# A running merge of three attention groups, and wide matmuls for the values of the new tokens

**Profiler page.** How to read it: one execution, slowest core, us unless ns; L and a number is a source line. 1 busy time by engine, 2 the same in 40 slices (tenths; PEclk the granted TensorE clock), 3 DMA queues, 4 the chain that set the end, 5 groups by cost and what they waited for, 6 DMA issues and landing times.

```text
span 1548.2 us, 25710 instructions; the slowest of 8 cores (1525.4 to 1548.2 us)
## 1 busy us (share of the span) xinstructions
PE 1435.8 (93%) x8657; PEld 770.1 (50%) x8657; DVE 866.0 (56%) x1651; ACT 620.0 (40%) x1354; POOL 258.6 (17%) x287
## 2 busy tenths in 40 slices
PE   4799999898876999997999999999999999999997
PEld 2565555464543445554555555555455454454443
DVE  2654655563654466664534346555755645656776
ACT  3454555444653466665222225422122021121554
POOL 2400000000453455554100001100000000000010
PEclk9899999898886999998999999999999999999999
DMA  9685717798783511118722134798999999430211
GB/s 226 137 132 104 136 54 101 137 203 168 156 195 62 90 35 36 36 27 165 119 34 22 21 83 131 121 173 145 176 162 167 158 170 146 126 82 1 82 69 69
DMA packets 123233, 172.44 MB, mean 111 GB/s; under 512 B 28990, under 2 KB 94583, under 8 KB 122336
## 3 DMA queue, kind: packets, MB, share of 16 engines
q0 software_dynamic: 55200, 43.52, 23.0%
q1 hardware_dynamic: 66368, 83.28, 20.6%
q10 hardware_dynamic: 1536, 43.99, 13.2%
HBM read 184.95 MB, written 75.68 MB: 168 GB/s over the span
## 4 chain that ended last, share of the span: by engine, by line
PE 83%; DMA 6%; issue 3%; ACT 3%; DVE 3%; POOL 1%; SPq 1%; another core or an unknown queue 0%; DVEq 0%; ACTq 0%; POOLq 0%
PE psum L680 73%; PE psum L801 2%; DMA vp<-kvst 2%; PE psum L1141 1%; DMA wi<-w_in 1%; PE psum L933 1%; PE psum L903 1%; PE psum L944 1%; DMA smq<-vs 1%; DMA xt<-x 1%; DMA mscr<-md 1%; PE psum L1447 1%; SPq L231 1%; PE psum L1509 1%; ACT pr L922 0%
## 5 line engine op out<-in xcount | busy, mean ns | idle before, releaser
L680 PE MATMUL psum<-wm,rT 128*128 128x512 bf16 (+1 forms) x1088 | 241.1, 379 | 0.0
L680 PE MATMUL psum<-h2T,wm 128*128 128x411 bf16 (+1 forms) x1280 | 225.8, 339 | 0.0
L1801 DVE TENSOR_TENSOR xb<-psum,xb 128x512 f32<-128x512 f32 (+1 forms) x272 | 187.7, 690 | 42.0 <-PE psum L680 30.0
L680 PE MATMUL psum<-wr,hT 128*128 128x512 bf16 x768 | 187.4, 396 | 7.5 <-ACT gs L1300 3.1
L680 PEld LDWEIGHTS psum<-h2T,wm 128*128 128x128 bf16 x1280 | 124.6, 98 | 98.4 <-issue 2.0
L1787 DVE TENSOR_TENSOR rT<-psum,rl 128x411 bf16<-128x411 f32 (+1 forms) x160 | 93.6, 586 | 142.0 <-ACT rl L1785 141.8
L680 PEld LDWEIGHTS psum<-wm,rT 128*128 128x128 bf16 (+1 forms) x1088 | 104.3, 97 | 128.0 <-issue 4.3
L680 PE MATMUL psum<-hT,wi 128*128 128x512 bf16 x640 | 151.6, 383 | 4.5 <-DMA wi<-w_in 3.0
L1785 ACT ACTIVATE rl<-psum 128x411 f32<-128x411 f32 (+1 forms) x160 | 81.9, 512 | 141.1 <-PE psum L680 141.0
L680 PE MATMUL psum<-wi,hT 128*128 128x512 bf16 (+1 forms) x496 | 119.6, 389 | 7.8 <-DVE kvst L840 7.7
L680 PE MATMUL psum<-hT,t1w 128*128 128x411 bf16 (+1 forms) x640 | 120.5, 342 | 4.6 <-ACT sg L1658 4.6
(11 more groups left out here) (202 smaller groups left out, 1972.8 us busy)
## 6 DMA issues: line engine op xcount, KB each, us to landing
ks<-ck ACTq DMA_DIRECT2D x16, 1023.5 KB, 25.3
vs<-cv ACTq DMA_DIRECT2D x16, 1023.5 KB, 23.4
oscr<-ogs SPq DMA_DIRECT2D x32, 256.0 KB, 4.6
wm<-w_up POOLq DMA_DIRECT2D x8, 1024.0 KB, 31.3
wm<-w_dn POOLq DMA_DIRECT2D x8, 1024.0 KB, 45.3
y<-xb SPq DMA_DIRECT2D x16, 512.0 KB, 2.6
kt<-rk SPq DMA_DIRECT2D x17, 432.0 KB, 3.3
xr<-x SPq DMA_DIRECT2D x14, 512.0 KB, 4.0
```

The costliest lines, as they stand in the source:

```text
L680: ins = e.matmul(out, lhsT=l, rhs=r, start=(i == 0), stop=(i == n - 1))
L1801: dve.op(lambda e, b=b, xv=xv, rows=rows: e.tensor_tensor(out=xv, in0=ps[0:rows, b, :], in1=xv, op=ALU.add), reads=[bank_t[b], x1_t[t]], w ...
```

**Old kernel.**

| what | value |
|---|---|
| time, median of 3 runs | 1553.86 us (1549.68 to 1561.83) |
| profiled execution, its time | 1549.29 us |
| profiled execution, its span on the slowest core | 1548.2 us |
| TensorE (PE) busy | 1435.8 us, 93% |
| VectorE (DVE) busy | 866.0 us, 56% |
| ScalarE (ACT) busy | 620.0 us, 40% |
| GpSimd (POOL) busy | 258.6 us, 17% |
| share of the chain of waits that is TensorE | 83% |

**Reference program.**

```python
for g in range(ATT_GROUPS):
    ...
    if kv_cache is None:
        o, lse = dilated_attn_prompt(aq[:, :, g], ak[:, :, g], av[:, :, g], dil, nk, bias)
    else:
        o, lse, kb, vb = dilated_attn_sample(aq[:, :, g], ak[:, :, g], av[:, :, g],
                                             kv_cache[g][0], kv_cache[g][1], dil, nk, bias, ATT_WINDOWS[g])
    outs.append(o)
    lses.append(lse)
alpha = jax.nn.softmax(jnp.stack(lses, axis=0), axis=0)
att_out = jnp.sum(alpha[..., None] * jnp.stack(outs, axis=0), axis=0)
```

**Change tried.**

- Group 1 loads the output and the maximum and sum of group 0, uses the smaller of the two negated maxima in its own exponentials, adds the rescaled output of group 0 to its own and writes the sum to scratch. Group 2 does the same with that one running result and divides at the end.
- The matmuls of the new tokens' values take four probabilities as weights and 512 columns of values as the moving side, into four rows; ScalarE copies them out, and transposes at the end bring them into place. They run one head later.
- The row of the new token and the 127 rows of the cache are loaded into separate tiles by separate queues' semaphores, so that neither load waits for the other.
- Rings: `md` 2 to 4 buffers, `kvst` 5 to 6, `sc` 4 to 3; the ring for the second rescaled output is gone. Buffers of group 2's loads are half as large.
- In the scheduler's model a DMA takes 1 us longer and its issue 0.15 us longer, and the loads of cache rows 6 us more.
- Ten of the copies of the caches (`d2d`) are issued in the gate stage, and the loads of the per-layer inputs (`ple_load`) one MLP block ahead of their use.

```diff
-    sring, o = ringbuf("sc", o, 512, F32, 4)
+    sring, o = ringbuf("sc", o, 512, F32, 3)
     pring, o = ringbuf("pr", o, 512, BF16, 6)
     tring, o = ringbuf("pT", o, 512, BF16, 3)
-    mdring, o = ringbuf("md", o, 32, F32, 2)
+    mdring, o = ringbuf("md", o, 32, F32, 4)
...
-        state["kv"], o = ringbuf("kvst", o, 512, F32, 5)
-        state["ac1"], o = ringbuf("ac1", o, 512, F32, 2)
+        state["kv"], o = ringbuf("kvst", o, 512, F32, 6)
+        state["oga"], o = ringbuf("oga", o, 512, F32, 2)
...
+        if before is not None:
+            nm, nm_t = before
+            dve.op(lambda e: e.tensor_tensor(out=md[:, 0, :], in0=md[:, 0, :], in1=nm, op=ALU.min), reads=[md_t, nm_t], writes=[md_t])
...
+            ml2, ml_t, mlkey = mlring.next()
+            ml = ml2[:, 0:32].rearrange("p (c i) -> p c i", c=2)
+            cw, cw_t, _ = cwring.next()
+            dd, ee = cw[:, 0:16], cw[:, 16:32]
+            for c in range(2):
+                sp.dma(ml[:, c, :].rearrange("p (a r) -> p a r", a=4), mscr[h, 0, c].rearrange("(a p r) -> p a r", p=128, r=4),
+                       mlkey + "_%d" % c, reads=[mscr_t[0][h]], writes=[ml_t])
...
+            if g == 1:
+                oa, oa_t, oakey = state["oga"].next()
+                sp.dma(oa.rearrange("p (i c) -> p i c", i=4), oscr[0, h].rearrange("(i p r) c -> r p i c", p=128, r=4)[blk],
+                       oakey, reads=oscr_t[0][h], writes=[oa_t])
...
+                if g == 1:
+                    before = strm(ml[:, 0, :], blk)[:, i:i + 2], ml_t
+                u = scores(g, h, [t, t + 1], Bt, B_t, mdt(t), md_t, before)
...
+                dve.op(lambda e, blk=blk: e.tensor_tensor(out=strm(dd, blk), in0=strm(md[:, 0, :], blk), in1=strm(ml[:, 0, :], blk),
+                                                          op=ALU.subtract), reads=[md_t, ml_t], writes=[cw_t])
+                act.op(lambda e, blk=blk: e.activation(out=strm(ee, blk), in_=strm(dd, blk), func=AF.Exp), reads=[cw_t], writes=[cw_t])
+                a0, a0_t, _ = accring.next()
+                pool.op(lambda e, a0=a0, oa=oa, blk=blk: e.tensor_tensor(
+                    out=a0.rearrange("p (i c) -> p i c", i=4), in0=oa.rearrange("p (i c) -> p i c", i=4),
+                    in1=strm(ee, blk).unsqueeze(2).broadcast_to([128, 4, 128]), op=ALU.mult),
+                    reads=[oa_t, cw_t], writes=[a0_t])
+                dve.op(lambda e, og3=og3, ob=ob, a0=a0: e.tensor_tensor(out=og3, in0=bank(ob), in1=a0, op=ALU.add),
+                       reads=[bank_t[ob], a0_t], writes=[og_t])
...
-            sp.dma(og3.rearrange("p (g c) -> p g c", g=2),
-                   oscr[:, h].rearrange("g (p r) c -> p g (r c)", r=16)[:, :, 512 * blk:512 * blk + 512],
-                   okey, reads=oscr_t[0][h] + oscr_t[1][h], writes=[ogl_t])
-            ogs.append((og3.rearrange("p (g i c) -> p g i c", g=2, i=4), ogl_t))
+            sp.dma(og3, oscr[1, h].rearrange("(p r) c -> p (r c)", r=16)[:, 512 * blk:512 * blk + 512],
+                   okey, reads=oscr_t[1][h], writes=[ogl_t])
...
-            for i in range(4):
-                dve.op(lambda e, i=i: e.scalar_tensor_tensor(
-                    out=ak[:, 128 * i:128 * (i + 1)], in0=ps[:, ob, 128 * i:128 * (i + 1)],
-                    scalar=ee[:, 2, 4 * blk + i:4 * blk + i + 1], in1=a0[:, 128 * i:128 * (i + 1)],
-                    op0=ALU.mult, op1=ALU.add), reads=[bank_t[ob], cw_t, a0_t], writes=[ak_t])
+            dve.op(lambda e: e.tensor_tensor(out=a0, in0=bank(ob), in1=a0, op=ALU.add), reads=[bank_t[ob], a0_t], writes=[a0_t])
+            pool.op(lambda e: e.tensor_tensor(
+                out=ak.rearrange("p (i c) -> p i c", i=4), in0=a0.rearrange("p (i c) -> p i c", i=4),
+                in1=den[:, 4 * blk:4 * blk + 4].unsqueeze(2).broadcast_to([128, 4, 128]), op=ALU.mult),
+                reads=[a0_t, cw_t], writes=[ak_t])
...
-            a1, a1_t, _ = state["ac1"].next()
             pool.op(lambda e, a0=a0, o4=o4, blk=blk: e.tensor_tensor(
-                out=a0.rearrange("p (i c) -> p i c", i=4), in0=o4[:, 0, :, :],
-                in1=ee[:, 0, 4 * blk:4 * blk + 4].unsqueeze(2).broadcast_to([128, 4, 128]), op=ALU.mult),
+                out=a0.rearrange("p (i c) -> p i c", i=4), in0=o4,
+                in1=ee[:, 4 * blk:4 * blk + 4].unsqueeze(2).broadcast_to([128, 4, 128]), op=ALU.mult),
                 reads=[ogl_t, cw_t], writes=[a0_t])
-            if blk % 2:
-                pool.op(lambda e, a1=a1, o4=o4, blk=blk: e.tensor_tensor(
-                    out=a1.rearrange("p (i c) -> p i c", i=4), in0=o4[:, 1, :, :],
-                    in1=ee[:, 1, 4 * blk:4 * blk + 4].unsqueeze(2).broadcast_to([128, 4, 128]), op=ALU.mult),
-                    reads=[ogl_t, cw_t], writes=[a1_t])
-            else:
-                for i in range(4):
-                    act.op(lambda e, a1=a1, i=i, o4=o4, blk=blk: e.activation(
-                        out=a1[:, 128 * i:128 * (i + 1)], in_=o4[:, 1, i, :], func=AF.Copy, scale=ee[:, 1, 4 * blk + i:4 * blk + i + 1]),
-                        reads=[ogl_t, cw_t], writes=[a1_t])
-            pool.op(lambda e, a0=a0, a1=a1: e.tensor_tensor(out=a0, in0=a0, in1=a1, op=ALU.add), reads=[a0_t, a1_t], writes=[a0_t])
...
+    def sample_rows(buf, cache, new, g, b, new_t):
+
+        v, t, key = buf
+        W = WINS[g]
+        sp.dma(v[1:128, :], cache[b, DILS[g]:W:DILS[g], :], key, writes=t[0:1], after=state["x_in"], slack=6.0)
+        sp.dma(v[0:1, :], new[b, W - 1:W, :], key + "n", reads=[new_t], writes=t[1:2], slack=6.0)
...
-            W = WINS[g]
-            vt_, vt_t, key = (state["smk"].next() if g < 2 else state["smq"].next())
-            sp.dma(vt_, cv[g][b, 0:W:DILS[g], :], key, writes=[vt_t])
-            sp.dma(vt_[0:1, :], vs[g][b, W - 1:W, :], key, reads=[vsn_t[g]], writes=[vt_t])
-            vts.append((vt_, vt_t))
-
-        def rest():
+            buf = state["smk"].next() if g < 2 else state["smq"].next()
+            sample_rows(buf, cv[g], vs[g], g, b, vsn_t[g])
+            vts.append(buf)
+
+        def rest(after):
             bi = gring.next()
 
             def mm(e):
-                for h in range(4):
-                    for g in range(3):
-                        c = 16 * g + 4 * b + h
-                        ins = e.matmul(ps[:, bi, h:h + 1], lhsT=vts[g][0][:, 128 * h:128 * (h + 1)], rhs=pT_s[:, c:c + 1],
-                                       start=(g == 0), stop=(g == 2))
+                for g in range(3):
+                    c = 16 * g + 4 * b
+                    ins = e.matmul(ps[32 * b:32 * b + 4, bi, :], lhsT=pT_s[:, c:c + 4], rhs=vts[g][0], start=(g == 0), stop=(g == 2))
                 return ins
-            pe.op(mm, reads=[pTs_t] + [v[1] for v in vts], writes=[bank_t[bi]])
-            dve.op(lambda e: e.tensor_copy(out=attT[:, :, 2048 + b:2049 + b], in_=ps[:, bi, 0:4].unsqueeze(2)),
+            pe.op(mm, reads=[pTs_t] + vts[0][1] + vts[1][1] + vts[2][1], writes=[bank_t[bi]], after=after)
+            act.op(lambda e: e.copy(out=state["sov"][32 * b:32 * b + 4, :], in_=ps[32 * b:32 * b + 4, bi, :]),
+                   reads=[bank_t[bi]], writes=[state["sov_t"]])
+        return rest
...
+    def sample_out():
+
+        bi = gring.next()
+
+        def tr(e):
+            for h in range(4):
+                ins = e.transpose(out=ps[:, bi, 128 * h:128 * (h + 1)], in_=state["sov"][:, 128 * h:128 * (h + 1)], identity=identf)
+            return ins
+        pe.op(tr, reads=[state["sov_t"], cf_t], writes=[bank_t[bi]])
+        for h in range(4):
+            dve.op(lambda e, h=h: e.tensor_copy(out=attT[:, h, 2048:2052], in_=ps[:, bi, 129 * h:129 * h + 97:32]),
                    reads=[bank_t[bi]], writes=[att_t[16]])
...
-        else:
-            later()
-        later = sample_values(h)
+            later = sample_values(0)
...
+        if h:
+            later([])
+            later = sample_values(h)
...
         if c == 1:
+            later([])
+            sample_out()
```

More of the change, by code:

```diff
@@ L98 @@
 class Op:
-    __slots__ = ("i", "eng", "fn", "us", "deps", "order", "semkey", "nbytes", "prio", "val", "seen", "t0", "t1", "left", "succ", "osucc", "ready", "dmaus", "last")
+    __slots__ = ("i", "eng", "fn", "us", "deps", "order", "semkey", "nbytes", "prio", "val", "seen", "t0", "t1", "left", "slack", "succ", "osucc", "ready", "dmaus", "last")
     def __init__(self, i, eng, fn):
@@ L110, in __init__ @@
         self.prio = i
+        self.slack = 0.0
         self.val = None
@@ L220, in op, with dma @@
         return o
-    def dma(self, out, in_, semkey, reads=(), writes=(), after=()):
+    def dma(self, out, in_, semkey, reads=(), writes=(), after=(), slack=0.0):
         n = 1
@@ L232, in dma @@
                           nbytes=nb, after=after)
-        o.us = 0.9 if self.name == "pool" else 0.55
+        o.us = 0.9 if self.name == "pool" else 0.7
+        o.slack = slack
         o.dmaus = nb * (40.0 / run + (0.028 if cast else 0.05)) / 16000.0
```

(150 more changed lines are left out.)

**Outcome.** Slower: a run takes 8.2% more time than it did.

The change made the kernel slower. It takes 1685.88 us against 1553.86 us before, a ratio of 1.0824 with a 95% interval of 1.0773 to 1.0874. Runs in which a die of the chip showed a lower granted clock are left out of the ratios and of the medians of the experiments. The profiled execution spans 1684.7 us on the slowest core. TensorE is busy for as long as before (1436.7 us), so all of the added time is time in which it waits.

The account below looks back on a forecast made before the run. TensorE was taken to set the pace, though not full, beside group 2 and the start of retention; 9 + 5 + 3 + 5 - 4 = 18 us less gave 1536 us, range 1512 to 1560.

Parts of the forecast that it names:

- The step that failed: Beside group 2 and the start of retention: new-token value loads start earlier and apart, removing 9 of TensorE's 10.4 us waits.
- The rival: Group 1: extra loads saturate the queues, key and value store buffers free later, TensorE stalls 35 us, about 1571 us; slower 0.15.
- The 4 us taken off for it: Group 1: small strided loads at DMA share 0.81 and a longer chain before each exponential give 4 us back.
- Wide matmuls: New tokens' values on TensorE: a wide f32 matmul estimated at 2.64 us, saving about 2 x 2.6 = 5 us.
- 3 us for the clock: TensorE behind the new tokens' value matmuls: a higher granted clock gives perhaps 3 us.
- 5 - 4 us for the merge and the rings: Group 2's halved loads, less ScalarE scaling and larger rings save 5 us; group 1's added loads and chain cost 4 us.
- The moves counted as zero: The change's other moves, outside the summed terms, were counted as 0 us.

**Why the prediction was wrong.**

**The main cause.** The change loads 127 cache rows where 128 were loaded, so that the new token's row can come by itself. A DMA of 127 rows moved at the pace of one of the 16 DMA engines: where it ran alone, the DMA share was 0.07, and 254 KB took 11.2 us, 23 GB/s. Behind it the next issue on SyncE's queue stood for 3.4 to 22.3 us, 113.9 us over the twelve value loads alone, and all other loads and stores of that queue stood with it. The twelve key loads did the same earlier: from 75 to 225 us TensorE was busy for 117.3 us in place of 149.5. With the 127 rows split into 126 and 1, and every compute engine's order unchanged, the kernel took 1521.35 us in place of 1685.88. With 127 in place of 128 rows alone put into the kernel before, it took 1719.91 us in place of 1549.95. The loss is shown from both sides.

**The step that failed** is "the change starts the loads earlier and apart, so I take 9 of the 10.4 us as gone". It weighed the dependence that goes away and gave the new load itself, of 127 rows, no price; the key loads, which get the same row count, were counted at nothing. TensorE's wait for the value rows was 37.3 us after the change, not 1.4, and the queue behind them cost more than that. The shape of the new access, `v[1:128]`, stood in the diff; no row shown of the trace before had a load with such a row count, and that was a reason to give it a wide price.

**The rival was the wrong one.** The forecast's strongest way to a slower kernel was that group 1's extra strided loads saturate the DMA queues, for 35 us. They did not: between 310 and 375 us the DMA share was 0.64 after the change and 0.75 with 126 and 1 rows, against 0.81 before, and with 126 and 1 rows TensorE was busy for 79.7 and 54.0 us in the two stretches from 225 to 375 us, against 77.9 and 55.4 us before. The 4 us taken off for it are not seen in these stretches. The next one, 375 to 440 us, did fill with 126 and 1 rows (DMA share 1.01 against 0.84 before), and TensorE was busy for 50.9 us in it against 57.8 before; from 440 to 510 us it was busy for 58.2 against 47.3. What stopped the changed kernel was one slow transfer at the head of SyncE's queue, with a DMA share of 0.07 where nothing else ran.

**The rest of the sum was too small, and as near as it was in part by luck.** With the row count mended, the change is worth 1549.95 - 1521.35 = 28.6 us, and 20 to 32 us by the interval of the ratio, where the sum said 18.
- Loads: 10.4 us of waits before; with 126 and 1 rows none of the four matmul groups waits for them.
- Wide matmuls: the four groups of narrow ones took 5.25 + 2.64 + 5.25 + 4.40 = 17.5 us, the wide ones 2.73 + 2.73 + 5.28 + 2.73 = 13.5 us. The estimate of 2.64 us at full clock was good, and 4 us came of the 5.
- Clock, rings and merge: the granted clock between 440 and 510 us rose from 0.71 to 0.95. Up to the last matmul of the retention chunks the gain is 23.9 us (715.3 us before, 691.4 us with 126 and 1 rows), of which the waits and matmuls above make 14. The other 10 us stand against 3 us for the clock and 5 - 4 us for the merge and the rings, and were not taken apart.
- The moves counted as zero (cache copies in the gate stage, inputs loaded a block ahead) lie behind that point. From the last retention matmul to the last up-projection matmul the kernel took 1388.0 - 715.3 = 672.7 us before, 1354.3 - 691.4 = 662.9 us with 126 and 1 rows, and 1524.4 - 858.1 = 666.3 us after the change. Over all eight cores these times are 670.9 to 672.7, 660.3 to 663.7 and 660.8 to 666.7 us. So about 10 us were there, where the forecast had nothing, and the changed kernel has most of them as well. Which of the moves brings it was not tried.
- With 128 rows loaded, the new token's row behind them again and the rest of the change in place, nothing of the gain is left (ratio 1.0008). The last retention matmul came at 725.9 us there, 10.6 us later than before, and the stages behind it took 661.8 us. So the forecast's gain in the attention stage came only together with the separate loads. That edit also gives another order of work, so how much is the loads and how much the order stays open.

Those ends are read from the timelines of two matmul groups, here for the changed kernel (line, engine, operation, count: duration ns min/median/max, first and last start us, forms):

```profile
L1478 PE MATMUL psum<-vr,mT x128: 219/219/311, 639.4 to 858.1; 128*128 128x128 bf16 x128
```

```profile
L682 PE MATMUL psum<-h2T,wm x1280: 334/337/549, 1114.9 to 1524.4; 128*128 128x411 bf16 x146, 128*128 128x408 bf16 x37
```

At the end of the first group the changed kernel is 858.1 - 715.3 = 142.8 us behind; the later stages give back some 6 us, which leaves a loss of about 136 us in the two profiled spans (1684.7 against 1548.2 us).

**What to carry to other kernels.**

Before a tile's load is cut into parts, look at the row count of each part: on SyncE's queue, a DMA of 127 or 118 rows moved at the pace of one or two of the 16 engines (DMA share 0.07 and 0.14), while 121 and 126 rows did not hold up the queue (the issues behind them took about 0.25 us), and the loss was gone with 128 rows. In these runs, then, a row that must come from elsewhere is better taken out so that a count with a large divisor up to 16 remains, or the remainder is split once more: here one more DMA of a single row was worth 164.5 us. And when every engine including DMA is idle, look at the queue's own timeline: here issues that lasted 10 us were a blocked queue, and what stood behind it appeared in the waits under quite other names.

**What the hardware showed that was not expected.**

- One row less in a 128-row load cost 170 us over 24 loads, 7.1 us a load, although it moves less data (one run, 1719.91 us against 1549.95).
- The issue of a 2 KB load was held for up to 22.3 us behind a 254 KB load; in the profile it shows as the duration of the small DMA's issue, not as a wait on a semaphore. Where nothing else ran, it was held for 11.2 us.
- With 118 rows, at about twice the pace, some 40% of the loss was left: the kernel was 1578.56 - 1514.96 = 63.6 us above the one with 121 rows, where with 127 rows it was 164.5 us above the one with 126. The interval of the 118-row ratio (1.008 to 1.035) does not tell this from half.
- Waits ascribed to VectorE (30.7, 24.2 and 23.1 us, each once) vanished or shrank to at most 4.9 us from 375 to 510 us when one row of a load was moved: VectorE was only the last link, twice behind the blocked queue and once (23.1 us) behind a load that the blocked queue had made late and that then met weight loads.
